# First stage of a decoder step: ada_w in 256 x 512 blocks, norm 0 by quarters, first V lap inside the stream

**Profile.** One profiled execution on the slowest core, in us unless ns is written; L12 is line 12 of the kernel. 1 busy time (PEld: TensorE's weight loads), 2 busy tenths in 40 slices (PEclk: granted clock), 3 DMA queues, 4 the chain that ended last, 5 costly groups with the idle time before them and its releaser, 6 DMA issues.

```text
span 3559.8 us, 54972 instructions
## 1 busy us (share of the span) xinstructions
PE 3357.8 (94%) x23769; PEld 3086.6 (87%) x23769; DVE 1757.7 (49%) x2693; ACT 1100.9 (31%) x1364; POOL 95.2 (3%) x149
## 2 busy tenths in 40 slices
PE   6699999999999987999999999996599999999997
PEld 2398988989889877999999999996599999999997
DVE  0333554635546366444444444445834555555555
ACT  0332323323232223333323332333323333333333
POOL 0000000000000010000000000000100000000000
PEclk6599999999999998999999999997799999999998
DMA  8686768677686755766666666663164444444442
GB/s 259 218 267 203 234 208 272 201 245 230 209 275 201 245 195 182 237 226 225 216 217 221 216 214 219 218 221 103 57 220 152 150 148 149 152 150 148 151 152 71
DMA packets 644098, 701.11 MB, mean 197 GB/s; under 512 B 21117, under 2 KB 623549, under 8 KB 643529
## 3 DMA queue, kind: packets, MB, share of 16 engines
q1 hardware_dynamic: 622400, 619.26, 54.4%
q0 software_dynamic: 20512, 74.97, 6.6%
q10 hardware_dynamic: 946, 3.37, 0.3%
HBM read 656.04 MB, written 41.48 MB: 196 GB/s over the span
## 4 chain that ended last, share of the span: by engine, by line
PE 86%; DMA 6%; DVE 5%; ACT 1%; issue 1%; POOL 0%; SPq 0%; POOLq 0%; DVEq 0%; ACTq 0%
PE pair L1173 26%; PE pair L1175 25%; PE pair L1174 25%; DMA sb_raw<-in_ada_w 6%; PE adab L1187 5%; DVE sb_silu_g L782 1%; DVE sb_w_lo L742 1%; PE m L1161 1%; PE m L1359 1%; PE m L1325 1%; PE pair L1161 1%; DVE sb_big L988 1%; PE m L1201 0%; ACT sb_w_hi L505 0%; PE m L1355 0%
## 5 line engine op out<-in xcount | busy, mean ns | idle before, releaser
L742 DVE TENSOR_TENSOR sb_w_lo<-sb_raw,sb_w_hi 128x1024 fp32r<-128x1024 f32 x792 | 965.3, 1223 | 1314.5 <-ACT sb_w_hi L505 1308.4
L1173 PE MATMUL pair<-sb_h_hi,sb_w_hi 128*128 128x320 f32 x4480 | 1411.8, 315 | 38.8 <-DVE sb_h_lo L821 19.5
L505 ACT ACTIVATE sb_w_hi<-sb_raw 128x1024 fp32r<-128x1024 f32 x792 | 838.4, 1059 | 1939.5 <-PE pair L1175 1168.9
L1175 PE MATMUL pair<-sb_h_hi,sb_w_lo 128*128 128x320 f32 x4480 | 1390.5, 310 | 0.0
L1174 PE MATMUL pair<-sb_h_lo,sb_w_hi 128*128 128x320 f32 x4480 | 1390.0, 310 | 0.0
L1173 PEld LDWEIGHTS pair<-sb_h_hi,sb_w_hi 128*128 128x128 f32 x4480 | 847.3, 189 | 89.3 <-issue 48.5
L1174 PEld LDWEIGHTS pair<-sb_h_lo,sb_w_hi 128*128 128x128 f32 x4480 | 847.8, 189 | 0.0
L1175 PEld LDWEIGHTS pair<-sb_h_hi,sb_w_lo 128*128 128x128 f32 x4480 | 846.8, 189 | 0.0
L1173 PE MATMUL pair<-sb_y_hi,sb_w_hi 128*128 128x320 f32 x1856 | 581.5, 313 | 10.9 <-DVE sb_y_lo L976 10.9
L1174 PE MATMUL pair<-sb_y_lo,sb_w_hi 128*128 128x320 f32 x1856 | 575.6, 310 | 0.0
L1175 PE MATMUL pair<-sb_y_hi,sb_w_lo 128*128 128x320 f32 x1856 | 575.4, 310 | 0.0
(11 more groups left out here) (173 smaller groups left out, 1437.9 us busy)
## 6 DMA issues: line engine op xcount, KB each, us to landing
sb_raw<-in_ada_w SPq DMA_DIRECT2D x384, 512.0 KB, 4.9
sb_raw<-in_ffn_w_in SPq DMA_DIRECT2D x352, 512.0 KB, 3.7
sb_raw<-in_ret_w_in SPq DMA_DIRECT2D x192, 512.0 KB, 6.0
sb_raw<-in_ffn_w_out SPq DMA_DIRECT2D x176, 512.0 KB, 3.6
sb_big<-in_state_ret POOLq DMA_DIRECT2D x32, 1024.0 KB, 8.1
sb_raw<-in_ret_w_out SPq DMA_DIRECT2D x64, 512.0 KB, 4.2
out_state_ret_sample<-sb_big POOLq DMA_DIRECT2D x32, 1024.0 KB, 5.8
out_state_ret_prompt<-sb_o_s POOLq DMA_DIRECT2D x8, 512.0 KB, 3.6
```

The lines of the kernel that those rows point to most:

```text
L505: A(w_hi[s][:, :, :], raw[slot][:, :, :], ACT.Copy).then_inc(hi_done, 1)
L742: V.tensor_tensor(w_lo[s][:, :, :], raw[slot][:, :, :], w_hi[s][:, :, :].bitcast(F32), ALU.subtract)\
L1173: MM(out, wh, hi[:, c, :], start=first and k == 0, stop=False)
L1175: ins = MM(out, wl, hi[:, c, :], start=False, stop=last and k == BK - 1)
```

**Timings so far.**

| | us |
|---|---|
| median of three runs | 3559.27 |
| lowest and highest of them | 3559.07, 3560.72 |
| the profiled execution, its own time | 3561.66 |
| its span in the profile | 3559.8 |
| TensorE busy | 3357.8 (94%) |
| VectorE busy | 1757.7 (49%) |
| ScalarE busy | 1100.9 (31%) |
| HBM read | 656.04 MB |

**Task.**

```python
mod = silu(c) @ ada_w[i] + ada_b[i]                  # (sequences, 6*D), D = 2048; 9 sequences: 1 prompt, 8 samples
sh1, sc1, g1, sh2, sc2, g2 = jnp.split(mod, 6, axis=-1)
h = rmsnorm(x, norm_mix_g[i]) * (1.0 + sc1[:, None]) + sh1[:, None]
proj = h @ w_in                                      # layer 0: q, k, v, g of eight retention heads
...                                                  # retention, w_out, residual with g1
h = rmsnorm(x, norm_ffn_g[i]) * (1.0 + sc2[:, None]) + sh2[:, None]
x = x + g2[:, None] * swiglu(h, ffn_w_in[i], ffn_w_out[i])
```

**Modification.** ada_w for the first stage comes in blocks of 256 rows by 512 columns, also 512 KB, into six slots of their own that lie on buffers free at that time; a strip is now eight blocks and 512 columns, there are eight strips, and their partial sums alternate between two PSUM banks. Strips come as a shift strip and a scale strip of the same four chunks, so that each pair completes one quarter of the modulation. The turning of x is put between ada blocks 4 to 11, the norm's sums and row factors between later ada blocks, and h is made by quarters. The V lap runs by quarter over both strips (quarter 0 of strip 0, quarter 0 of strip 1, and so on): gemm blocks 0 to 3 stand between ada blocks 49 and 63, gemm blocks 4 to 7 behind them. Its 8 interleaved ada blocks become 4, and the next laps are shifted by one half lap; the total number of ada blocks stays. The table is loaded in two parts, and the c rows are turned ahead of the other constants. The diff, cut to its core:

```diff
+PRE_STRIPS, PRE_SLOTS = ADA0 // 2, 6
+PRE_BLOCKS = 8 * PRE_STRIPS
+FIRST = [(j, k) for k in range(4) for j in range(2)]
...
+            tab[KPAD * f + c::2 * KPAD, C_HALF + NC9 * f + c] = 1.0
...
-    head = [True, True, False]
-    laps = head + (head + [False]) * (H - 1) + [False]
-    laps += [True, True] + [True, False, True] * (FF_STEPS - 1) + [False] + [False]
-    laps += [True, True] + [False] * 3 * (FF_STEPS - 1) + [False]
-    place, owed = 4 * ADA0, 0
-    gemms, adas = [], list(range(4 * ADA0))
-    for n, ada in enumerate(laps):
-        for k in range(8):
+    head, none = [True] * 4 + [False] * 2, [False] * 2
+    halves = [False, True] + [True] * 3 + [False] + (head + none) * (H - 1) + none
+    halves += [True] * 4 + ([True] * 2 + none + [True] * 2) * (FF_STEPS - 1) + none + none
+    halves += [True] * 4 + none * 3 * (FF_STEPS - 1) + none
+    place, owed = 0, 0
+    gemms, adas = [], [None] * PRE_BLOCKS
...
+        pre = [t.rearrange("p (k n) -> p k n", k=2) for t in
+               (vT[:, :, :].rearrange("p c t -> p (c t)"), v_s[:, :, :, :].rearrange("p c b t -> p (c b t)"),
+                v_tok[:, :, :].rearrange("p c t -> p (c t)"), o_s[:, :, :].rearrange("p c t -> p (c t)"),
+                big[:, 6144:7168], big[:, 7168:8192])]
...
+        pre_bank = [adab, mbank[0]]
...
-            for n in range(2):
-                for _ in range(4):
-                    load_ada(0)
-            for _ in range(1, ADA0 // 2):
-                for _ in range(8):
-                    load_ada(0)
+            def load_pre(b):
+                n, i = divmod(b, 8)
+                col = (SC1 if n % 2 else SH1) * P + 512 * (n // 2)
+                e = b % PRE_SLOTS
+                if b >= PRE_SLOTS:
+                    sp.wait_ge(ada_done, b - PRE_SLOTS + 1)
+                elif b >= 4:
+                    sp.wait_ge(c_turned, 1)
+                src = a["ada_w"][0][256 * i:256 * i + 256, col:col + 512].rearrange("(k p) c -> p k c", p=P)
+                sp.dma_start(pre[e], src).then_inc(pre_in[e], 16)
...
-            head(0, False)
+            for b in range(48):
+                load_pre(b)
+            C.n["ada"], C.n["adas"] = PRE_BLOCKS, ADA0
+            for g, (j, k) in enumerate(FIRST):
+                load_block(block_of(w_in, 512 * k, VCOL + BN * j), 0 if k >= 2 else None)
+                for b in {1: (48, 49, 50), 2: (51, 52, 53), 3: (54, 55, 56), 4: (57, 58, 59), 5: (60, 61, 62, 63)}.get(g, ()):
+                    load_pre(b)
+            load_k16(w_in, [KCOL, QCOL], ada=0)
+            for n in range(8):
+                load_block(block_of(w_in, 512 * (n % 4), GCOL + BN * (n // 4)), 0 if n < 4 else None)
...
-            for _ in range(ADA0):
-                copy_ada()
-            split_ahead()
-            norm(0, GAIN_MIX, mods[0], SH1, ada=True)
+            def copy_pre(n):
+                act.wait_ge(ada_done, 8 * n + 8)
+                if n:
+                    act.wait_ge(pre_folded, n)
+                A(ada_sb[:, :], pre_bank[n % 2][:, 0:BN], ACT.Copy).then_inc(pre_copied, 1)
+            def first_group(q):
+                act.wait_ge(n_xr, q + 1)
+                act.wait_ge(group_mod, q + 1)
+                for c in range(4 * q, 4 * q + 4):
+                    t = scratch[:, c, 0:TP]
+                    last = A(t, t, ACT.Identity, scale=gate_pool[:, c, 0:1], bias=mod0[:, SH1 + c, 0:1])
+                last.then_inc(n_act, 1)
+                act.wait_ge(n_act, q + 1)
+                act.wait_ge(n_smp, q + 1)
+                A(h_hi[:, 4 * q:4 * q + 4, :], scratch[:, 4 * q:4 * q + 4, :], ACT.Copy).then_inc(n_hi, 1)
+            for i in range(2):
+                act.wait_ge(pair_free[i], 4)
+            for q in range(4):
+                A(scratch[:, 4 * q:4 * q + 4, :], X[:, 4 * q:4 * q + 4, :], ACT.Square).then_inc(n_sq, 1)
+            copy_pre(0), copy_pre(1), copy_pre(2)
+            first_group(0)
+            copy_pre(3), copy_pre(4)
+            first_group(1)
+            split(), split()
+            copy_pre(5)
+            first_group(2)
+            split(), split()
+            copy_pre(6)
+            split(), split()
+            copy_pre(7)
+            first_group(3)
+            act.wait_ge(const_in, 16)
+            C.n["adas"] = ADA0
...
-            head(first=True, steps=False)
+            split(), split()
+            lap({2: [lambda: finish_v(0)], 3: [lambda: finish_v(1)]}, ada=True, pend=True)
+            lap({7: [lambda: finish_g(0)]}, ada=True, pend=True)
...
+            def mod_pre(n):
+                dve.wait_ge(pre_folded, n + 1)
+                chunk = (SC1 if n % 2 else SH1) + 4 * (n // 2)
+                for f in range(2):
+                    at = 64 * (n % 2) + 2 * NC9 * f
+                    bias = ada_bT[:, chunk + 2 * f:chunk + 2 * f + 2].unsqueeze(2).broadcast_to([P, 2, NC9])
+                    src = mbank[2][:, at:at + 2 * NC9].rearrange("p (c n) -> p c n", c=2)
+                    V.tensor_tensor(mod0[:, chunk + 2 * f:chunk + 2 * f + 2, :], src, bias, ALU.add).then_inc(mod_dve, 1)
+            def first_group(q):
+                dve.wait_ge(mod_dve, 4 * q + 4)
+                g = gains[:, GAIN_MIX + 4 * q:GAIN_MIX + 4 * q + 4].unsqueeze(2).broadcast_to([P, 4, NC9])
+                V.scalar_tensor_tensor(gate_pool[:, 4 * q:4 * q + 4, :], mod0[:, SC1 + 4 * q:SC1 + 4 * q + 4, :], 1.0, g,
+                                       ALU.add, ALU.mult).then_inc(group_mod, 1)
+                dve.wait_ge(group_mod, q + 1)
+                t = samples(scratch[:, 4 * q:4 * q + 4, TP:T])
+                then(V.tensor_tensor(t, t, by_token(gate_pool, 4 * q, 4), ALU.mult))
+                settle()
+                V.tensor_tensor(t, t, by_token(mod0, SH1 + 4 * q, 4), ALU.add).then_inc(n_smp, 1)
+                dve.wait_ge(n_hi, q + 1)
+                V.tensor_tensor(h_lo[:, 4 * q:4 * q + 4, :], scratch[:, 4 * q:4 * q + 4, :],
+                                h_hi[:, 4 * q:4 * q + 4, :].bitcast(F32), ALU.subtract).then_inc(h_ready, 1)
             dve.wait_ge(pool_set, 1)
+            dve.wait_ge(c_turned, 1)
+            V.tensor_copy(csT[:, :, 0:NC9], mbank[0][:, 0:DC * NC9].rearrange("p (c n) -> p c n", c=DC)).then_inc(cs_ready, 1)
             dve.wait_ge(rows_turned, 1)
-            V.tensor_copy(csT[:, :, 0:NC9], mbank[0][:, 0:DC * NC9].rearrange("p (c n) -> p c n", c=DC))
             V.tensor_copy(gains[:, :], mbank[1][:, 0:P])
-            V.tensor_copy(ada_bT[:, :], mbank[1][:, P:P + 12 * DC]).then_inc(cs_ready, 1)
-            dve.wait_ge(cs_ready, 1)
-            take_mod()
+            then(V.tensor_copy(ada_bT[:, :], mbank[1][:, P:P + 12 * DC]))
             for s in range(8):
                 dve.wait_ge(x_turned, s + 1)
                 V.tensor_copy(X[:, 2 * s:2 * s + 2, :], pair[s % 2][:, :, 0:T]).then_inc(pair_free[s % 2], 1)
-            take_mod()
-            for _ in range(2, ADA0):
-                take_mod()
-            split_ahead()
-            dve.wait_ge(mod_dve, ADA0)
-            norm(0, GAIN_MIX, mods[0], SH1, SC1, ada=True)
+            settle()
+            mod_pre(0)
+            for q in range(4):
+                dve.wait_ge(n_sq, q + 1)
+                V.tensor_reduce(silu_g[:, q, :], scratch[:, 4 * q:4 * q + 4, :].rearrange("p c t -> p t c"),
+                                axis=AX.X, op=ALU.add).then_inc(n_part, 1)
+            dve.wait_ge(n_ss, 1)
...
+            mod_pre(1)
+            dve.wait_ge(n_rstd, 1)
...
+            dve.wait_ge(n_rb, 1)
+            rb = mbank[1][:, 0:T].unsqueeze(1).broadcast_to([P, 4, T])
+            for q in range(4):
+                V.tensor_tensor(scratch[:, 4 * q:4 * q + 4, :], X[:, 4 * q:4 * q + 4, :], rb, ALU.mult).then_inc(n_xr, 1)
+            dve.wait_ge(n_xr, 4)
+            first_group(0)
+            mod_pre(2), mod_pre(3)
+            first_group(1)
+            mod_pre(4)
+            split(), split()
+            mod_pre(5)
+            first_group(2)
+            split(), split()
+            mod_pre(6)
+            split(), split()
+            mod_pre(7)
+            first_group(3)
+            dve.wait_ge(const_in, 16)
+            C.n["adas"] = ADA0
...
+            def pre_block(b):
+                n, i = divmod(b, 8)
+                e = b % PRE_SLOTS
+                pe_.wait_ge(pre_in[e], 16 * (b // PRE_SLOTS) + 16)
+                if i == 0 and n >= 2:
+                    pe_.wait_ge(pre_copied, n - 1)
+                for k in range(2):
+                    for f in range(2):
+                        at = KPAD * (2 * k + f)
+                        ins = MM(pre_bank[n % 2][at:at + KPAD, 0:BN], csT[:, 2 * i + k, :],
+                                 pre[e][:, k, BN * f:BN * f + BN], start=i == 0, stop=i == 7)
+                ins.then_inc(ada_done, 1)
+            def fold_pre(n):
+                pe_.wait_ge(pre_copied, n + 1)
+                if n:
+                    pe_.wait_ge(mod_dve, 2 * n)
```

(159 more changed lines are left out.)

24 lines of the change are left out of this document (13 added, 11 removed).

**Outcome.** New time over old: 0.9952, so close to no change.

The changed kernel takes 3543.38 us (median of five runs, 3540.03 to 3548.27) beside 3560.72 us for the kernel before in five runs: a ratio of 0.9952, 95% interval 0.9938 to 0.9967. That is 17.3 us faster, where 3526 us, about 33 us faster, was predicted; the time lies just above the range that ended at 3542. The profiled execution took 3540.78 us.

The account below looks back on a forecast made before the run. The ada stream, DMA-bound at 321 GB/s, sets the pace until the first gemm block, TensorE afterwards. V lap's end moves from 198.7 to 161 us; less 2 for owed ada blocks and 3 for refills, the forecast is 3526 us, range 3516 to 3542.

Parts of the forecast that it names:

- 10 us of work: V lap's end: gemm block 6 starts near 151 us; two gemm and four ada blocks take 9.5 us, ending near 161.
- refilling the raw slots: Behind gemm blocks 6 and 7, which are split late: refills of the four raw slots take 3 us off the gain.
- The last ada block was forecast for 139 us: End of the ada stream: 7 us off, 2 to 4 us added for slow-clock gemm blocks, block 63 taken near 139.
- the four ada blocks owed to later laps: Laps after V: four ada blocks moved there cost TensorE 0.5 us each, 2 us in all.
- the old hole: Ada stream before the change: TensorE turns x for 14.5 us and frees no slot; alternation and two more slots save 7 us.
- a block per 1.63 us: Ada stream: every DMA engine busy at 321 GB/s, one 512 KB block per 1.63 us; six more blocks fit, 10 us.
- a last block at 134.0 us: Kernel before: the last ada block is taken at 134.0 us, then about 28 us pass with the norm alone.
- the forecast's sum: V lap's end, from 198.7 to 161 us, less 2 us for owed ada blocks: 36 us gain at best.
- 2 to 4 us for a slow clock: Ada stream: gemm blocks put inside it run on a slow clock and add 2 to 4 us.
- the strongest way to a slower kernel: Interleaved part: half clock, gemm blocks 7.5 us not 3.6, stream 35 us or more longer, 3568 us; slower's chance 0.03.
- the forecast had 12 us: Ada block 63 to gemm block 6: gemm block 4 3.6, fold and modulation 2, last quarter's h 4.9, split 1.2 us.

**Why the prediction was wrong by half, and what made the time.**

The direction and the mechanism were right: what stood behind the ada stream moved into it, and the kernel became faster, 3543.4 us from 3560.7. The size was not: about 33 us were forecast, 17.3 came.

**Main cause of the gain.** Before the change, 27.5 us passed between the last ada block (135.5 us) and the first gemm block (162.9 us), for norm 0: from 137 to 163 us TensorE worked 8.2 us and the DMA engines were busy 38 per cent of the time. With the norm made inside the stream but the whole V lap left behind it, 4.1 us pass there (129.1 to 133.2 us), and the kernel took 3541.7 us: 19.5 us faster than before, as much as the full change. Its first gemm block starts 29.8 us earlier than before; 23.4 us of that are the norm's pause, 6.3 us the stream itself, which ends earlier. (What the 2 KB rows, the six slots and the turning of x between blocks each brought was not run by itself.) Not all of it is gained, because the old pause also filled the four raw slots and the split slots ahead of the V lap, and TensorE then ran through that lap without a wait; without the pause the lap ends in waits for weights.

**The step that failed: the waits at the end of the V lap.** From gemm block 6 to the K lap the forecast had 10 us of work and took off only 3 us for refilling the raw slots. The trace has 20.2 us (154.3 to 174.6 us), so the waits and the half clock at the V lap's end cost 10.2 us, 7.2 more than allowed. Two more terms missed in the same direction. The last ada block was forecast for 139 us and came at 142.4, 3.4 us late. And K's first matmul starts 24.5 us earlier than before, but the second head's scores only 19.5 us: 5.0 us are lost between them, where 2 had been allowed for the four ada blocks owed to later laps. Together that is 13.6 us, which takes the 33 us to the 19.5 us that the two traces are apart. The 2 us from there to the 17.3 us of the medians lie within the spread of single executions.

**The half of the V lap inside the stream gave nothing.** By the forecast's own terms, an estimate, it was worth about 5 us: with all eight gemm blocks behind the stream the sum would have put the K lap 5 us later. But K's first matmul started at 174.6 us with four gemm blocks behind the stream and at 174.8 us with eight, and the second head's scores at 243.5 and 244.0 us. What eats it, in the order of time:

- *The hole of the stream.* The forecast took 7 us off the old hole by putting the turning of x between ada blocks. The blocks did alternate, but a new hole came behind them, and the 24th ada block was multiplied at 66.9 us where it had been 68.5 before: 1.7 of the 7 us. In the new hole ScalarE squares all of x (4.75 us) before it copies the first strip's sums, TensorE stands in front of the first fold from 45 to 50.8 us, frees no slot, and the stream moves 147 GB/s from 40 to 60 us. With that copy put first, on top of the three edits named below, the kernel went from 3530.8 to 3524.3 us. A second such stand, 6.8 us, from 84 to 91 us in front of the fold for the fourth strip, behind the first quarter of h, was not tried. Of the 3.4 us by which the last ada block came late, 1.5 us are a misreading: the forecast started from a last block at 134.0 us in the kernel before, and it was at 135.5. The rate worked the other way: the forecast had a block per 1.63 us, and from 100 to 120 us the stream ran at 378 GB/s (512 KB per 1.39 us), so the holes also ate a rise in rate that the forecast had not seen.
- *The end of the V lap.* TensorE waits 4.0 and 0.5 us for ada blocks and 2.8 us for ScalarE, gemm block 6 runs at half clock from 155 to 158 us, and so do the last two ada blocks, the fold and the first 4 us of K. Two causes were told apart. Gemm blocks 6 and 7 hold two raw slots until the last quarter of h is made; and two loads of state_ret, 1 MB each, collide with the refill. With the last two V blocks split before the last quarter of h the gain rose by 3.4 us, with the first loads of state_ret put 12 gemm blocks later by 2.9 us, with both by 7.3 us; in the traces the second head's scores came 1.3, 1.4 and 5.4 us earlier. So neither the held slots nor the collision alone explains the loss. Each of the two alone is within the spread of the times and of the traces; both together stand out of it but for a hair (3535.1 to 3540.1 us against 3540.0 to 3548.3 for the change).
- *ScalarE's order.* Its copy of V out of PSUM stood behind a split that waited for a weight block. Put ahead of that split, on top of the two edits, K's first fold came at 165.3 us instead of 168.9 us, and the median was 3530.8 us instead of 3536.5 us; but the second head's scores came only 1.5 us earlier and the profiled executions of the two took the same time, so its size stays open.

With all four mends the kernel takes 3524.3 us, a gain of 38 us. That is near the 36 us that the forecast's sum gave with nothing taken off for waits, but it is not that sum come true: the last ada block is taken at 133.7 us, where 139 had been forecast, and K's first matmul starts at 156.0 us, where 161 had been. In the change as it was made, the work left TensorE's path as forecast, and waits took the place of half of it.

**What was right.** Gemm blocks inside the stream run at full clock after the first: the first takes 5.5 us, the next ones 3.7 us, so the forecast 2 to 4 us for a slow clock covered it, and the strongest way to a slower kernel (half clock all through) did not come. From the last ada block to gemm block 6 the forecast had 12 us, the trace 11.9 (142.4 to 154.3 us), along the path that it named: gemm block 4, the fold, the last quarter of h, and a split. The rest of the kernel kept its pace: 19.5 us of difference at 244 us and 19.5 us at 2436 us.

ScalarE never takes a later ready instruction ahead of an earlier waiting one in these traces: the copy waits behind the squares, and V's copy behind the split. The Trainium skill, "PSUM — Partial Sum Buffer", section "Engine vs sequencer instructions", says the same: the queues of ScalarE, VectorE and GpSimd are strictly first in, first out. The two kernels in which only such an instruction was moved agree: in each the instruction ran earlier.

**What to carry to other kernels.**

A pause that everyone waits in also fills buffers. When work is moved into it, list what the pause prefetched, and follow each queue (weights, slots, the copies out of PSUM) through the first lap behind it; otherwise part of what was won is waited away there, as 10 us were here. In an in-order engine, put the short instruction that frees something for another engine ahead of the long one that frees nothing, and put a split that frees a slot ahead of a wait. Loads that were gated on progress have to be gated anew when that progress comes earlier.

**What the runs showed of the hardware.**

The ada stream of 1 KB rows with four slots ran at 321 GB/s with all DMA engines busy; with 2 KB rows, six more slots and some gemm blocks of 1 KB rows between, it ran at 378 GB/s over 20 us. The share of the two, longer rows and more transfers in flight (ten slots instead of four), was not separated. The Trainium skill, "DMA: Bandwidth & Descriptors", section "Why small descriptors are slow (HBM only)", gives a fixed cost of about 3 cycles per packet beside one cycle per 32 bytes; by an estimate from it, 1 KB packets take 35 cycles and 2 KB packets 67, which would raise the rate by 4 per cent. Measured were 18 per cent, so here that cost is at most a part.

The clock row of the profile is to be read with the durations. After the change it shows 1.00 from 20 to 40 us, where it showed 0.57 before; yet eight matmuls of an ada block take 1.08 us there and 0.64 us at 58 us, and turning two of the sixteen column chunks of x takes 1.83 us, as before (14.52 / 8 = 1.82 us). So TensorE was at its half level in both, and the higher number there marks no gain. Later the two agree: TensorE was busy for 1.15 of the 4 us from 166 to 170 us, the row then shows 0.50 for 170 to 174 us, and K's first matmuls follow each other at 0.27 us instead of 0.15.
